# Heads stage of a hybrid trunk layer: state updates, sigmoids and decayed keys in another order

### What is the reference?

```python
def hgrn2_scan(q, f, i, s0):
    ...
    def step(S, inp):
        qc, lfc, kc, vc = inp
        b = jnp.cumsum(lfc, axis=2)
        inter = jnp.einsum('bhtd,bhde->bhte', qc * jnp.exp(b), S)
        rel = jnp.where(mask, b[:, :, :, None, :] - b[:, :, None, :, :], -jnp.inf)
        attn = jnp.einsum('bhtd,bhtsd,bhsd->bhts', qc, jnp.exp(rel), kc)
        o = inter + jnp.einsum('bhts,bhse->bhte', attn, vc)
        bL = b[:, :, -1]
        S = jnp.exp(bL)[..., None] * S + jnp.einsum('bhsd,bhse->bhde', kc * jnp.exp(bL[:, :, None] - b), vc)
        return S, o
    S, o = lax.scan(step, s0.astype(jnp.float32),
                    (chunks(q), chunks(jnp.log(ff)), chunks(1.0 - ff), chunks(i)))
...
    def forget(z, lbd):
        f = lbd + (1.0 - lbd) * jax.nn.sigmoid(z.astype(jnp.float32))
        return f.reshape(B, T, HG_HEADS, HG_DK)
    o_f, s_f = hgrn2_scan(q, forget(hff, lb[0]), i, s0[:, 0])
    o_b, s_b = hgrn2_scan(q[:, ::-1], forget(hfb, lb[1])[:, ::-1], i[:, ::-1], s0[:, 1])
```

### What was edited?

Per head: (1) VectorE and TensorE go through `states` ahead of the next head's `q` (logarithm and scans) instead of after it. (2) The two sigmoids of the next head, before at levels 3 and 5 each with its own Identity, both come at level 4, and the two Identities at level 5 in a step `fa`. The six projection half blocks, before at levels 0 to 5, are at levels 0, 1, 2, 3, 5 and 6. (3) The exponentials of the decayed keys signal after each direction, VectorE multiplies each direction by itself, and TensorE's transposes wait by direction.

```diff
-        STEPS += projections(0)[1:2] + [("f", 0, 0)] + projections(0)[2:4] + [("f", 0, 1)] + projections(0)[4:6]
+        STEPS += projections(0)[1:2] + [("f", 0, 0), ("fa", 0, 0)] + projections(0)[2:4] + [("f", 0, 1), ("fa", 0, 1)] + projections(0)[4:6]
...
-                if todo:
+                if todo and lv != 4:
                     STEPS.append(todo.pop(0))
-                if h + 1 < H and lv in (3, 5):
-                    STEPS.append(("f", h + 1, lv // 2 - 1))
+                if h + 1 < H and lv in (4, 5):
+                    STEPS += [(("f", "fa")[lv - 4], h + 1, d) for d in range(2)]
...
             if h + 1 < H:
-                STEPS += [("kT", h), ("q", h + 1)]
+                STEPS += [("kT", h), ("states", h), ("q", h + 1)]
                 drain((24, 27, 28)[h])
             else:
                 STEPS += [("hi", ("br", 1, 0)), ("kT", h)]
-            STEPS.append(("states", h))
+            if h + 1 == H:
+                STEPS.append(("states", h))
...
                     evac(halves(Fb[:, d, :]), st, ACT.Sigmoid, src=as2(pair(1 - d)))
-                    act.wait_ge(free[1 - d], USE[st][2])
+                elif k == "fa":
+                    h, d = st[1], st[2]
+                    act.wait_ge(free[1 - d], USE["f", h, d][2])
                     if h == 0 and d == 0:
                         act.wait_ge(s_lbr, 1)
                     a.activation(Fb[:, d, :], Fb[:, d, :], ACT.Identity, scale=oml[:, d, h:h + 1], bias=lb[:, d, h:h + 1]).then_inc(s_fa, 1)
...
-                    ins.then_inc(s_ebl2, 1)
+                        ins.then_inc(s_ebl2, 1)
...
-                    dve.wait_ge(s_ebl2, h + 1)
-                    v.tensor_tensor(E[0], Kb, E[0], ALU.mult).then_inc(s_ksb, 1)
-                    own(s_ksb)
+                    for d in range(2):
+                        dve.wait_ge(s_ebl2, 2 * h + d + 1)
+                        v.tensor_tensor(E[0][:, d, :], Kb[:, d, :], E[0][:, d, :], ALU.mult).then_inc(s_ksb, 1)
+                        own(s_ksb)
...
-                    pe.wait_ge(s_ksb, h + 1)
                     for d in range(2):
+                        pe.wait_ge(s_ksb, 2 * h + d + 1)
                         begin(pe, ("kT", h, d))
```

### Where does the old version spend its time?

One profiled execution on the slowest core, in us unless ns is written; L12 is line 12 of the kernel. 1 busy time (PEld: TensorE's weight loads), 2 busy tenths in 40 slices (PEclk: granted clock), 3 DMA queues, 4 the chain that ended last, 5 costly groups with the idle time before them and its releaser, 6 DMA issues.

```text
span 1264.9 us, 24228 instructions
## 1 busy us (share of the span) xinstructions
PE 1171.6 (93%) x10653; PEld 772.7 (61%) x10653; DVE 570.1 (45%) x834; ACT 354.1 (28%) x562; POOL 137.2 (11%) x192
## 2 busy tenths in 40 slices
PE   5989999999998979669899699999999999999996
PEld 3767888888988868569778334444444444444442
DVE  5676516565178778878875511111111111111112
ACT  3322325555467667454321300000000000000000
POOL 1022001111000010100001001111111111111001
PEclk9989999999999999789999699999999999999999
DMA  9712521111332222224646899999999999999994
GB/s 353 261 34 84 183 67 55 61 43 61 99 100 72 78 93 68 82 99 183 226 127 232 312 383 400 392 391 390 391 391 392 391 391 390 391 390 395 397 400 140
DMA packets 111904, 296.81 MB, mean 235 GB/s; under 512 B 7092, under 2 KB 33076, under 8 KB 111800
## 3 DMA queue, kind: packets, MB, share of 16 engines
q1 hardware_dynamic: 108280, 284.25, 59.5%
q0 software_dynamic: 3520, 11.01, 3.7%
HBM read 278.47 MB, written 16.78 MB: 233 GB/s over the span
## 4 chain that ended last, share of the span: by engine, by line
PE 47%; DVE 3%; DMA 1%; ACT 1%; issue 0%; POOL 0%; POOLq 0%; DVEq 0%; ACTq 0%
PE ps L2073 27%; PE ps L2076 13%; PE ps L1719 1%; PE ps L1721 1%; PE ps L1720 1%; PE ps L2083 1%; PE ps L2056 1%; DVE arena L1327 1%; PE ps L2031 1%; PE ps L2018 0%; DMA arena<-xn_rows,arena 0%; DMA arena<-in_w_out_dram 0%; DVE w_lo L1198 0%; ACT w_hi L973 0%; DVE arena L1591 0%
## 5 line engine op out<-in xcount | busy, mean ns | idle before, releaser
L2073 PE MATMUL ps<-arena 128*32 128x512 f32 x1952 | 254.5, 593 | 0.9 <-ACT arena L1172 0.9
L1719 PE MATMUL ps<-act_hi,w_hi 128*128 128x320 f32 x576 | 184.4, 320 | 6.0 <-DVE act_lo L1573 2.6
L1720 PE MATMUL ps<-act_lo,w_hi 128*128 128x320 f32 x576 | 178.9, 311 | 0.0
L1721 PE MATMUL ps<-act_hi,w_lo 128*128 128x320 f32 x576 | 178.9, 311 | 0.0
L2076 PEld LDWEIGHTS ps<-arena 128*32 128x32 f32 x1952 | 63.4, 110 | 146.1 <-issue 146.1
L2076 PE MATMUL ps<-arena 128*32 128x256 f32 x1952 | 150.0, 379 | 0.0
L2073 PE MATMUL ps<-w_raw,arena 128*32 128x512 f32 x1120 | 147.8, 600 | 1.4 <-DVE arena L1704 1.4
L1719 PE MATMUL ps<-w_hi,act_hi 128*128 128x512 f32 x280 | 113.8, 406 | 12.8 <-DVE arena L1231 4.7
L1719 PEld LDWEIGHTS ps<-act_hi,w_hi 128*128 128x128 f32 x576 | 109.3, 190 | 9.3 <-DVE act_lo L1573 3.0
L1721 PE MATMUL ps<-w_hi,act_lo 128*128 128x512 f32 x280 | 111.1, 397 | 0.0
L1720 PE MATMUL ps<-w_lo,act_hi 128*128 128x512 f32 x280 | 111.0, 397 | 0.0
(11 more groups left out here) (223 smaller groups left out, 1454.6 us busy)
## 6 DMA issues: line engine op xcount, KB each, us to landing
arena<-in_w_exp_up_dram SPq DMA_DIRECT2D x41, 1024.0 KB, 18.8
arena<-in_w_exp_down_dram SPq DMA_DIRECT2D x41, 1024.0 KB, 19.8
arena<-in_w_exp_gate_dram SPq DMA_DIRECT2D x40, 1024.0 KB, 19.8
w_raw<-in_w_exp_gate_dram SPq DMA_DIRECT2D x24, 1024.0 KB, 16.7
arena<-in_w_mod_dram SPq DMA_DIRECT2D x23, 1024.0 KB, 6.9
w_raw<-in_w_exp_up_dram SPq DMA_DIRECT2D x23, 1024.0 KB, 20.3
w_raw<-in_w_exp_down_dram SPq DMA_DIRECT2D x23, 1024.0 KB, 19.6
arena<-in_w_in_dram SPq DMA_DIRECT2D x17, 1024.0 KB, 5.3
```

Of the source, the lines that this page charges most:

```text
L1719: t.matmul(out, sh, mh, start=start, stop=False)
L1720: t.matmul(out, sh, ml, start=False, stop=False)
L1721: return t.matmul(out, sl, mh, start=False, stop=stop)
L2073: t.matmul(bank(2 * pr)[32 * s:32 * s + 32, :], lat[:, 32 * (s % 2):32 * (s % 2) + 32], w[:, kk, 512 * (s // 2):512 * (s // 2) + 512], sta ...
```

### What were the times without the change?

| what | value |
| --- | --- |
| median of 3 runs | 1268.86 us (1268.33 to 1269.41) |
| the profiled execution's own time | 1266.9 us |
| its span | 1264.9 us |
| TensorE / VectorE / ScalarE busy over the span | 93% / 45% / 28% |
| start of the logarithm's table load for heads 1, 2, 3 | 397.77, 451.66, 505.05 us |
| one sigmoid of 128x640 out of PSUM | 0.71 us |
| its scale and bias (Identity) | 0.92 us |
| one activation table load | 1.28 us |
| state updates on VectorE, one direction (copy and three updates) | 0.29 + 1.11 us |
| two products of a level on VectorE | 0.83 + 0.82 us |
| TensorE's clock in the slices of the stage (tenths) | 9 and once 7 |

### What happened to the run time?

The edit cost 1.0% of the run time.

The changed kernel takes 1281.41 us (median of 4 executions, 1280.98 to 1282.09) against 1269.13 us before: a ratio of 1.0100, 95% interval 1.0086 to 1.0115, or 12.3 us more. Slower was forecast, at 1275 us; the time lies 0.4 us above the range, which ended at 1281.

What follows compares the result with a forecast made beforehand. TensorE was taken to set the pace in the heads stage. Three boundaries, -2 + 2.1 + 2.1, gave +2 us, up to +11 with slow blocks; 1275 us was expected, range 1269.5 to 1281.

Steps and rivals of the forecast that it cites:

- The main cause: Between levels 4 and 5: TensorE, left without a block, idles some 4.9 us instead of 1.00 while level 5 awaits the second sigmoid.
- The lateness per head: At the transposes: the displaced block of 3.7 us now runs before them, so they start 4.2 us late.
- the clock loss: At the block after the new idle stretch before level 5: it may run slowly, 1.5 to 3 us per head.
- The step that failed: Between heads: updates first gives back 1.9 to 2.2 us; faster output matmuls in the first head may win back the rest.
- The forecast's sum: Over three head boundaries: -2 + 2.1 + 2.1 = +2 us without slow blocks, up to +11 with them; slower 0.73.
- The way to the other side: Removed wait and table loads count in full, levels hide the displaced block: 2 us per boundary, 1263 us; faster 0.12.

### Why the time rose by 12 us when 6 us were forecast

**The main cause was named rightly.** The change takes a projection block of 3.8 us out of the time between levels 4 and 5. Nothing else stands in TensorE's list for that time, and level 5 waits for a chain that begins when the fourth block ends: second sigmoid 0.70 us, table load 1.28, exponentials 1.42, two products, release of the bank. TensorE's idle time before level 5 rose from 1.00 us to 5.54 us in head 0 (4.9 were forecast), and the block was computed later, ahead of the transposes. With the block alone put back at level 4, all else as changed, the kernel took 1263.97 us instead of 1281.41: this is worth 17.4 us, more than the whole loss.

**Of the 17.4 us, some 5.7 are the clock and 11.7 the block.** After the idle time TensorE worked at a granted clock of 0.50, 1.2 GHz; level 5 took 1.33 us instead of 0.80, and from level 5 to level 6 it took 6.49 us instead of 4.44. With a repeated block in the idle time the clock stayed at 1.00 and the kernel took 1275.69 us, 5.7 us less, though it computed more. The forecast had put 1.5 to 3 us per head on this; it was 2.05, 2.37 and 2.46 us in the three heads, 6.9 us in all. The other 11.7 us (1275.69 - 1263.97) are three blocks moved from a gap into the path, 3.9 us each. Between level 1 and the transposes alone, the traces give 6.9 us for the clock and 10.6 us for the blocks.

**The lateness per head was right, once the clock is in.** The forecast said that the transposes come 4.2 us late, and 1.5 to 3 us more with a slow clock, so 5.7 to 7.2 us. From level 1 to the transposes heads 0 and 1 took 6.4 us more each, and head 2 4.9 us more, where the old kernel had itself waited 1.53 us before level 5. Without the clock loss, in the kernel with the repeated block, it was 10.8 us over three heads, 3.6 each instead of 4.2.

**The step that failed is what comes back between the heads.** The forecast gave the state updates, put ahead of the scans, about 2.1 us back per head, and let the first head's levels come 2 us early although its transposes came 4.2 us late, 6.2 us back there: some 10 us in all. For the first head its own terms give less: 4.2 us late, less 2.1 for the updates, less the same again for the faster output matmuls, is 0 and not -2. Measured from the transposes to the next head's level 1, 2.67 us came back in the first passage, 0.35 in the second and 0.03 in the third, 3.1 us in all. The updates did go earlier: the output matmuls no longer idled 3.60 us (5.26 in the second and third passages), and ran at the full clock, their first group in 0.61 us instead of 1.06. But TensorE then ran into the next waits, and the clock fell behind those instead.

- First passage: a gate block waited 2.37 us for its bank, which ScalarE empties only after the exponentials of level 0, and then took 5.29 us instead of 3.78. Where the block after the same wait ran at the full clock, in the two kernels with a block at level 4, this passage gave back 4.2 us.
- Second and third passage: level 0 came 1.77 and 2.06 us nearer to the transposes, about what was forecast. It is held by VectorE, which goes through state updates, scans, subtractions and products without a pause. They last 11.6 us in either order; only their start moved, from 4.41 us behind the transposes' start, when the logarithm is ready, to 2.64 us, when the chunk states are. But TensorE had idled 3.97 us before level 0, its granted clock from 475.2 to 482.0 us was 0.51, and from level 0 to level 1 it took 8.50 and 8.43 us instead of 7.08 and 6.40. That ate 1.42 and 2.03 us.

So the low clock moved from the output matmuls to level 0 and the first block behind it, and the forecast had put no price on a wait or a clock there.

**The sum, with the sizes that were measured.** The forecast's sum ran from +2 us without a clock loss to +11 us with 3 us of it per head, and about its middle, +6, was taken. With the measured 6.9 us of clock behind the idle time before level 5 it gives 2 + 6.9 = +9 us, about 1278 us. The 7.3 us that did not come back between the heads make +16; the displaced blocks cost 1.8 us less than forecast. That leaves +14.4 us, where the traces show +14.7 over these stretches and the medians +12.3; the profiled execution of the kernel before was 2.2 us faster than its median. The trace before had already shown a granted clock of 0.50 behind an idle time of 3.60 us, so behind an idle 4.9 us the loss was the likely case.

**The way to the other side did not happen, but half of it is real.** It said that removed wait and table loads count in full and the levels hide the displaced block. The updates first, alone, took 1265.3 us, 3.9 us less than before (ratio 0.9963, 0.9950 to 0.9976). The table loads brought nothing that could be measured: with the block at level 4, one load pair less per head and keys by direction on top of the updates first, the ratio was 0.9964 against 0.9963; the intervals would still hide 1 to 2 us. In the changed kernel ScalarE was idle 3.90 us between the two sigmoids of head 1, so 2.56 us of loads saved had nothing to shorten. ScalarE: Activation LUTs in the Trainium skill advises under "Rules for kernel authors" to group transcendentals by table set. The traces disagree on the worth: the grouping saved two loads of 1.28 us per head and gained nothing that was measured, and here it is free only as long as TensorE has a block to run while the second sigmoid waits for its input.

What stays open: the keys by direction were not run alone. They can matter only in the last head, the one place where the transposes wait for the keys. There nothing is seen of them: from the last level to the output matmuls it took 12.02 us before, 11.88 us in the changed kernel and 11.72 us with the sigmoids and blocks moved alone, where the keys are not divided. How much of the slow clock in the passages belongs to the new order, and how much to the single execution that was profiled, is open too.

### What carries over to other kernels?

When steps of several engines are interleaved in one fixed order, moving an instruction to save a table load moves a dependency too: before pulling a step earlier or later, write down what the busiest engine has to do while the longest chain through that step runs, and leave it a block of that length. A block moved out of a gap cost its own length here (3.9 us for a block of 3.8), plus what the clock lost behind the gap it left (2.05 to 2.46 us). And a gain at one wait is worth only the distance to the next one: follow the engine for two or three steps past the wait that is removed.

### What was not expected of the hardware?

The same idle time did not always lower the clock. Behind the idle 2.37 us before the gate block, the block's 24 matmuls took 5.3 us in the changed kernel (granted clock 0.63 from 416.2 to 420.8 us) and 5.3 us in the run with the updates first alone, but 3.8 us with the block kept at level 4 and with the idle time filled. Behind the idle 2.55 or 2.56 us before level 0 of head 0, which all six traces have, the block took 5.32 us in the changed kernel and with the updates first alone, and 3.79 us in the other four. As each kernel was profiled in one execution, it is not shown whether the kernel or the execution decides. Behind each of the idle times of 5.3 us and more before level 5, six in two kernels, the next level took 1.33 or 1.34 us instead of 0.80. And repeated work, worth nothing in itself, made the kernel 5.7 us faster.
